# Five late gathers of a PEER layer made by two instructions each, of 126 and of 2 rows

## The chip, the cores and the metric

The kernel runs on one core of one Trainium2 chip. The metric is the device time in microseconds of one launch, the median of the runs. The core has TensorE (matrix products), VectorE, ScalarE, GpSimd (POOL, which also issues the gathers) and SyncE (SP, which issues the plain transfers), and 16 DMA engines that move the data.

## The reference, cut to what matters

One decoder layer on 512 tokens of 1024 float32 values: a mixer of two kinds of attention, then a feed-forward part called PEER. Only PEER's end bears on this change:

```python
def peer_ffn(h, w_q, keys1, keys2, u_tab, v_tab):
    ...
    # each token: 8 heads choose 16 of 16384 experts each -> 128 expert ids and gates
    expert_id = jnp.take_along_axis(cand_id, pos, axis=-1)
    gate = jax.nn.softmax(top_score, axis=-1)
    ...
    def block(args):
        xb, idb, gb = args
        u_sel = u_tab[idb].astype(jnp.float32)
        act = jax.nn.gelu(jnp.einsum('tkd,td->tk', u_sel, xb.astype(jnp.float32)), approximate=False)
        return jnp.einsum('tk,tkd->td', gb * act, v_tab[idb].astype(jnp.float32))
```

Each token needs 128 rows of the table `u` and 128 rows of the table `v`, 4 KB each: 512 x 128 x 8 KB = 537 MB to gather.

## The kernel before, in words

The 512 tokens are four tiles of 128, one token on each partition. Work item n, from 0 to 511, is expert choice n % 128 of tile n // 128. For each item the 128 tokens' rows are gathered by one indirect DMA of POOL: 128 rows, one to each partition, whose table indices are the column `eid[...][:, c:c+1]`.

The first 288 items (`PAIRS`) gather a row of `u` and, later, a row of `v` from two tables. The last 224 items gather both at once, as one row of 8 KB from the joined table `peer_uv` (`gather_pair`, line 729). The prediction counts these items from 0 to 223. The last four of them (`SINGLE` and on, rows 220 to 223) are gathered in halves again: `u` first (line 731), and `v` after all of `u` (line 749).

VectorE forms for each item the dot product of the `u` half with the token (line 1759), in the order of the items, after its slot's semaphore has counted 16 for each gather into it. Four items make a quad. ScalarE applies the gelu to a quad's four dot products (line 1325). VectorE then scales the quad's weights (`scale_quad`, line 1745) when n - PAIRS is 1 modulo 4, just after the dot product of that item, for the quad before the one that item belongs to: so two items after the quad's own last. ScalarE spreads the four weights to four diagonal matrices (`spread_quad`, line 1333). TensorE multiplies these with the `v` halves and adds to the output in PSUM (`quad_rows`, line 1070): 16 recorded matrix products to a quad, and with them the slots come free (`v_free`). POOL waits for its slot's release before it gathers again. There are 18 slots (`PAIR_KB`), and `pair_slots` gives each item a slot, the count of gathers into it so far, and the release to wait for. After the last quad the output is copied out of PSUM (lines 1365 and 1777) and stored.

The order on each engine is written out by hand in one loop over n for each engine. The choice of experts for later heads is spread over the same loops (`choose`); the last head's ids are written by VectorE at line 1691 (link 11). SP's last work is the stores of the four tiles (line 630).

Of the kernel before, what the change touches and what calls it, by code (L numbers as in the profile page):

```python
# [11 lines left out]
U32 = mybir.dt.uint32  # L12

P = 128
D = 1024
T = 512
NT = T // P
# [9 lines left out]
PH, NKEYS, HALF, TOPK = 8, 128, 128, 16  # L27
KEY_BITS = 7
NS = 2 * PH
SEL = PH * TOPK  # L30
# [68 lines left out]
QUAD_ROWS = 9  # L99
SINGLE = NT * SEL - QUAD  # L100
HEAD_SOFT = 6
SOFT = {UK * (k + 1) - SOFT_BEFORE: k for k in range(PAIRS // UK)}


# [23 lines left out]
def pair_slots():  # L128

    free = {}  # L130
    for a in range(5):
        free[13 + a] = max(CONSUMED["v", n] for n in range(PAIRS) if n % 10 in (2 * a, 2 * a + 1))
    out, turns = {}, [0] * len(PAIR_KB)
    for n in range(PAIRS, NT * SEL):
        p = n - PAIRS
        slot = p if p < 13 else min(free, key=free.get)
        turns[slot] += 1
        out[n] = slot, turns[slot], free.get(slot, 0)
        free[slot] = CONSUMED["pair", n]
    return out  # L140


PAIR_AT = pair_slots()


# [183 lines left out]
def layer_kernel(nc, x, norm1_g, w_in, w_ab, sb_q_norm_g, sb_k_norm_g, sb_out_norm_g, gdn_conv_w, gdn_a_log,  # L329
# [20 lines left out]
    with ExitStack() as ctx:  # L350
# [8 lines left out]
        def at(kb, *shape):  # L359

            n = math.prod(shape)
            o = int(kb * KB)
            v = arena[:, o:o + n]
            if len(shape) == 2:
                v = v.rearrange("p (a b) -> p a b", a=shape[0])
            elif len(shape) == 3:
                v = v.rearrange("p (a b c) -> p a b c", a=shape[0], b=shape[1])
            return v
# [38 lines left out]
        def of_tiles(i0, i1, i2, i3):  # L407
# [19 lines left out]
        pair_row = [at(k, 2 * D) for k in PAIR_KB]  # L427
# [6 lines left out]
        eid = [at(89 + 0.5 * i, SEL).bitcast(U32) for i in range(2)]  # L434
# [12 lines left out]
        differ = at(99, 2 * TOPK * TOPK).bitcast(U32).rearrange("p (a m n) -> p a m n", a=2, m=TOPK)  # L447
        g2b = at(106, D)
        diag_w = [at(106 + 2 * i, QUAD, P) for i in range(2)]
        quad_w = [at(94.8125 + 0.0625 * i, QUAD) for i in range(2)]  # L450

        qs = [at(110, NS, P), at(122, NS, P)]
# [29 lines left out]
        pair_in = [sem(f"pair_in{i}") for i in range(len(PAIR_KB))]  # L482
# [5 lines left out]
        s = {n: sem(n) for n in (  # L488
            "ident_rdy", "consts", "g1_in", "par_in", "wab_in", "wout_in", "wo_part", "wq_in", "keys_in", "g2_in",
            "xss_rdy", "diag_rdy", "conv_done", "silu_done", "gsq_rdy", "rs_rdy", "gate_dve", "gate_act",  # L490
            "sq_rdy", "snorm", "qd_rdy", "decT_add", "dec_rdy", "s_rdy", "on_rdy", "osq_rdy", "osn_rdy",
            "l_rdy", "sp_rdy", "r_ps",
            "h2_rdy", "h2p_rdy", "e_out", "u_free", "v_free",
            "linked", "weighed", "gel_rdy", "z_clear", "e_head", "recip", "gel4", "scaled", "spread", "y_half", "y_out", "last_out", "stored")}

        def filled(kind, t, i=0, slot=0):

# [22 lines left out]
        def linked(t, h, link):  # L520

            return s["linked"], CHOICES.index((t, h)) * LINKS + link + 1
# [32 lines left out]
        @block.sync  # L555
        def _(sp):
            def w_block(g, b):
                block_ = BLOCK_COL[BLOCKS[g][b // 2]] // WCOLS + b % 2
                slot = b % WRING[g]
                if b >= WRING[g]:  # L560
                    sp.wait_ge(*filled("proj", g, 2 * (b - WRING[g]) + 1))
                sp.dma_start(wbuf[g][slot], w_in[block_]).then_inc(w_block_in[g][slot], 16)

            for t in range(GT):
                sp.dma_start(xs[:, t], x_d[:, t]).then_inc(x_in[t], 16)
            w_block(0, 0)
            sp.dma_start(g1c[:], norm1_g).then_inc(s["g1_in"], 16)
            sp.dma_start(wab, w_ab).then_inc(s["wab_in"], 16)
            for dst, src in pars:
                sp.dma_start(dst, src).then_inc(s["par_in"], 16)  # L570
            for b in range(1, NBLK):
                w_block(0, b)


            for t in range(GT, NT):
                sp.dma_start(xs[:, t], x_d[:, t]).then_inc(x_in[t], 16)


            for c in range(5, DC):
                sp.dma_start(w_out_s[0][c], w_out_d[:, c]).then_inc(s["wout_in"], 16)  # L580
            sp.wait_ge(*filled("y", 0, NL - 1))
            sp.wait_ge(*filled("y", 1, NL - 1))
            for t in range(GT):
                sp.wait_ge(*read("qk", t))
            for c in range(5):
                sp.dma_start(w_out_s[0][c], w_out_d[:, c]).then_inc(s["wout_in"], 16)
            sp.wait_ge(*filled("proj", 0, NUNIT - 1))
            sp.wait_ge(*filled("sback", 1, 0))
            for half in range(2):
                for c in range(DC):  # L590
                    sp.dma_start(w_q_h[half][c], w_q_d[:, c, half * NS // 2 * HALF:(half + 1) * NS // 2 * HALF]).then_inc(s["wq_in"], 16)
            sp.dma_start(keysT, keys_t[0].rearrange("a d n -> d a n")).then_inc(s["keys_in"], 16)
            sp.wait_ge(*filled("os", 0))
            sp.dma_start(g2b, norm2_g[0].partition_broadcast(P)).then_inc(s["g2_in"], 16)


            sp.wait_ge(*filled("q", 1, 3))
            for b in range(NBLK):
                w_block(1, b)
            sp.wait_ge(*filled("ss", 1, 1))  # L600
            sp.dma_start(w_out_s[1][2], w_out_d[:, 2]).then_inc(s["wout_in"], 16)
            for t in range(GT, NT):
                sp.wait_ge(*filled("y", t, NL - 1))
                sp.wait_ge(*read("qk", t))
            for c in (3, 4):
                sp.dma_start(w_out_s[1][c], w_out_d[:, c]).then_inc(s["wout_in"], 16)
            sp.wait_ge(*filled("mk", 3))
            sp.wait_ge(*filled("mv", 3))
            for c in range(5, DC):
                sp.dma_start(w_out_s[1][c], w_out_d[:, c]).then_inc(s["wout_in"], 16)  # L610
            sp.wait_ge(*filled("os", 3))
            for c in (0, 1):
                sp.dma_start(w_out_s[1][c], w_out_d[:, c]).then_inc(s["wout_in"], 16)
            sp.wait_ge(*read("st", 3))
            sp.wait_ge(s["on_rdy"], NT)
            for c in (0, 1, 2, 6):
                sp.dma_start(w_q_s[c], w_q_d[:, c]).then_inc(s["wq_in"], 16)
            sp.wait_ge(*filled("mix", 3, 1))
            sp.dma_start(keysT, keys_t[0].rearrange("a d n -> d a n")).then_inc(s["keys_in"], 16)
            sp.wait_ge(*filled("wo", 3, 1))  # L620
            for c in (3, 4, 5, 7):
                sp.dma_start(w_q_s[c], w_q_d[:, c]).then_inc(s["wq_in"], 16)

            for i in range(NT):

                for half in range(2 if i < NT - 1 else 1):
                    cols = slice(half * 512, (half + 1) * 512)
                    sp.wait_ge(s["y_out"], 2 * i + half + 1)
                    for q in range(NQ):
                        sp.dma_start(out_d[q * UK:(q + 1) * UK, i, cols], xs[q::NQ, i, cols]).then_inc(s["stored"], 16)  # L630
            sp.wait_ge(s["stored"], 16 * 2 * NQ * NT)

        @block.gpsimd
        def _(pool):
# [21 lines left out]
            for lv in range(NL):  # L656
                z = 1 << lv
                n = P // (2 * z)
# [54 lines left out]
            def gather_pair(n):  # L713

                i, c = divmod(n, SEL)
                slot, _, free = PAIR_AT[n]
                if c % TOPK == 0:
                    pool.wait_ge(*linked(i, c // TOPK, 11))
                if n == PAIRS:
                    pool.wait_ge(*filled("s", NT - 1, 3))  # L720
                elif n == PAIRS + 1:
                    pool.wait_ge(*filled("q", NT - 1, 3))
                elif 9 <= n - PAIRS < 13:
                    pool.wait_ge(s["u_free"], PAIRS - UB + 2 * (n - PAIRS - 9) + 2)
                if free:
                    pool.wait_ge(s["v_free"], free)
                which = bass.IndirectOffsetOnAxis(ap=eid[i % 2][:, c:c + 1], axis=0)
                if n < SINGLE:
                    pool.indirect_dma_start(pair_row[slot], None, peer_uv, which).then_inc(pair_in[slot], 16)  # L729
                else:  # L730
                    pool.indirect_dma_start(pair_row[slot][:, 0:D], None, u_d, which).then_inc(pair_in[slot], 16)
# [15 lines left out]
            for n in range(SINGLE, NT * SEL):  # L747
                i, c = divmod(n, SEL)
# [346 lines left out]
        def _(act):  # L1095
# [242 lines left out]
            for n in range(NT * SEL + 1):  # L1338
# [15 lines left out]
                if n == (NT - 1) * SEL + QUAD_ROWS + 2:  # L1354
                    finish(NT - 2)
                if (n + HEAD_SOFT) % TOPK == 0 and PAIRS <= n + HEAD_SOFT < NT * SEL:
                    soft_head((n + HEAD_SOFT - PAIRS) // TOPK)
                if n in SOFT:
                    soft(SOFT[n])
# [451 lines left out]
```

## Time and profile before

| | |
|---|---|
| Median of 3 runs | 1782.14 us (1781.15 to 1792.28) |
| The profiled execution's own time | 1786.11 us |
| Its span, first to last instruction | 1784.4 us |
| TensorE, VectorE, ScalarE busy | 1404.0, 1045.6, 348.7 us |
| POOL busy | 778.0 us |
| DMA | 599.48 MB, mean 336 GB/s |
| The chain that ended last, by engine | PE 41%, DMA 28%, issue 10%, VectorE 8% |

Times in the rows are microseconds from the start of the span. The busy time of an engine is an average over stages with different limits, so the end of the kernel is read by itself: what each engine did in the last 60 us, and what it waited for.

### The profile page before, as it was taken

The page shows a single profiled execution, that of the slowest core. Times are in us where ns is not written, and L with a number is a line of the kernel's source. Part 1 is how long each engine was busy: PE and PEld are TensorE (multiplying, and loading weights), DVE is VectorE, ACT ScalarE, POOL GpSimd, SP SyncE. Part 2 cuts the span into 40 slices and gives each one's busy share as a digit, 9 for nine tenths or more (in the row PEclk, how much of TensorE's full clock was granted, in tenths as well). Part 3 has the DMA queues.
Part 4 walks back from the last instruction along what each step waited for, and adds up shares of the span by engine and source line. Part 5 has one row for each costly group of instructions (what it writes and reads, how often), then busy time and mean ns, then how long its engine had stood idle before and what let it go on. Part 6 is the DMA issues. An engine that isn't in the chain of part 4 may idle for free.

```text
span 1784.4 us, 17811 instructions
## 1 busy us (share of the span) xinstructions
PE 1404.0 (79%) x5996; PEld 818.5 (46%) x5996; DVE 1045.6 (59%) x2838; ACT 348.7 (20%) x784; POOL 778.0 (44%) x847
## 2 busy tenths in 40 slices
PE   7999888578868988685766768768787787877777
PEld 6898567554435655473321546112233333333333
DVE  4623369255654587875765636454465666666653
ACT  3322321110324231101100001011122212222121
POOL 3000026255546556655655465655443243333331
PEclk9999999778779889867887779669999899899899
DMA  4223638579979999998999998999999999999995
GB/s 146 93 95 121 245 122 296 220 288 403 378 286 346 338 403 390 334 332 323 412 402 411 348 336 316 367 416 418 417 422 421 421 421 423 420 422 421 421 421 223
DMA packets 130315, 599.48 MB, mean 336 GB/s; under 512 B 15920, under 2 KB 15920, under 8 KB 97456
## 3 DMA queue, kind: packets, MB, share of 16 engines
q0 software_dynamic: 115776, 536.92, 76.3%
q1 hardware_dynamic: 14256, 61.15, 9.0%
q8 instruction: 48, 0.79, 0.2%
q14 instruction: 43, 0.35, 0.1%
q10 hardware_dynamic: 192, 0.26, 0.0%
HBM read 596.18 MB, written 2.10 MB: 335 GB/s over the span
## 4 chain that ended last, share of the span: by engine, by line
PE 41%; DMA 28%; issue 10%; DVE 8%; another core or an unknown queue 6%; ACT 3%; POOL 2%; DVEq 1%; ACTq 0%; SPq 0%; POOLq 0%
DMA arena<-in_peer_uv,arena 19%; PE psum L1070 7%; DMA arena<-in_peer_v,arena 7%; PE psum L1014 7%; PE psum L1051 5%; PE psum L775 5%; DVE arena L1759 3%; PE psum L773 2%; PE psum L995 1%; PE psum L893 1%; PE psum L876 1%; PE psum L886 1%; POOL arena L709 1%; PE psum L824 1%
## 5 line engine op out<-in xcount | busy, mean ns | idle before, releaser
L1759 DVE CUSTOM_DVE_ANT_0 arena<-arena,psum 128x1024 f32<-128x1024 f32 x512 | 622.9, 1218 | 378.3 <-DMA arena<-in_peer_uv,arena 228.1
L1070 PE MATMUL psum<-arena 128*128 128x512 f32 x896 | 436.9, 645 | 96.5 <-ACT arena L1333 96.5
L697 POOL DMA_INDIRECT arena<-in_peer_u,arena x288 | 274.5, 953 | 394.7 <-PE psum L838 226.5
L709 POOL DMA_INDIRECT arena<-in_peer_v,arena x288 | 272.2, 945 | 240.0 <-PE psum L1051 113.1
L729 POOL DMA_INDIRECT arena<-in_peer_uv,arena x220 | 206.8, 940 | 323.8 <-PE psum L1070 285.5
L1051 PE MATMUL psum<-arena 128*32 128x512 f32 x1152 | 261.4, 744 | 105.5 <-DMA arena<-in_peer_v,arena 65.7
L1070 PEld LDWEIGHTS psum<-arena 128*128 128x128 f32 x896 | 180.4, 207 | 356.8 <-issue 223.0
L1051 PEld LDWEIGHTS psum<-arena 128*32 128x32 f32 x1152 | 44.8, 123 | 267.1 <-issue 145.0
L1014 PE MATMUL psum<-arena 128*128 128x128 f32 x1024 | 134.1, 289 | 40.5 <-issue 39.4
L1014 PEld LDWEIGHTS psum<-arena 128*128 128x128 f32 x1024 | 126.6, 203 | 51.9 <-issue 51.8
L1333 ACT ACTIVATE arena<-arena 128x128 f32<-128x128 f32 x224 | 71.9, 392 | 308.1 <-DVE arena L1745 279.0
L775 PE MATMUL psum<-arena 128*128 128x256 f32 x512 | 124.8, 401 | 3.2 <-issue 2.3
L775 PEld LDWEIGHTS psum<-arena 128*128 128x128 f32 x512 | 100.6, 201 | 25.6 <-issue 9.8
L773 PE MATMUL psum<-arena 128*128 128x256 f32 x384 | 89.7, 392 | 4.3 <-ACT arena L1127 4.3
L773 PEld LDWEIGHTS psum<-arena 128*128 128x128 f32 x384 | 74.0, 196 | 21.4 <-issue 6.7
L995 PE MATMUL psum<-arena 128*128 128x512 f32 x96 | 46.7, 645 | 1.0 <-issue 1.0
L1271 ACT COPY arena<-psum 128x512 f32<-128x512 f32 x16 | 9.4, 587 | 180.3 <-PE psum L1014 106.6
L1325 ACT ACTIVATE arena<-arena 128x4 f32<-128x4 f32 x56 | 11.6, 208 | 165.9 <-DVE arena L1759 165.9
L1759 DVE DVE_READ_ACCUMULATOR2_ANT arena<- 128x1 f32 x512 | 43.6, 85 | 0.0
L1503 DVE SCALAR_TENSOR_TENSOR arena<-psum,arena 128x512 f32<-128x512 f32 (+1 forms) x22 | 14.1, 644 | 44.7 <-ACT arena L1158 34.6
L1426 DVE SCALAR_TENSOR_TENSOR arena<-arena,cwc 128x256 f32<-128x256 f32 x72 | 34.9, 485 | 5.6 <-issue 0.2
L810 PE MATMUL psum<-arena,ident 128*128 128x128 f32 (+2 forms) x44 | 13.2, 385 | 25.2 <-ACT arena L1163 17.1
(243 smaller groups left out, 1414.8 us busy)
## 6 DMA issues: line engine op xcount, KB each, us to landing
arena<-in_w_in SPq DMA_DIRECT2D x28, 1024.0 KB, 4.9
arena<-in_w_out SPq DMA_DIRECT2D x16, 512.0 KB
arena<-in_peer_w_q SPq DMA_DIRECT2D x16, 512.0 KB
arena<-in_peer_w_q SPq DMA_DIRECT2D x8, 1024.0 KB
arena<-in_peer_u,arena POOLq DMA_INDIRECT x292, 6.4
arena<-in_peer_v,arena POOLq DMA_INDIRECT x292, 21.5
arena<-in_peer_uv,arena POOLq DMA_INDIRECT x220, 27.8
arena<-in_x SPq DMA_DIRECT2D x4, 512.0 KB, 5.2
```

The lines of the kernel that those rows point to most:

```text
L697: pool.indirect_dma_start(row, None, u_d, bass.IndirectOffsetOnAxis(ap=eid[i % 2][:, c:c + 1], axis=0)).then_inc(landed, 16)
L709: pool.indirect_dma_start(row, None, v_d, bass.IndirectOffsetOnAxis(ap=eidT[k % (2 * PH // UH)][:, at_:at_ + 1], axis=0)).then_inc(landed, 16)
L729: pool.indirect_dma_start(pair_row[slot], None, peer_uv, which).then_inc(pair_in[slot], 16)
L773: mm = pe.matmul(ps[:, 0:TG], w[:, dc, k * P:(k + 1) * P], hT[g][:, dc], start=dc == 0, stop=dc == DC - 1)
L775: mm = pe.matmul(ps[:, 0:WCOLS], hT[g][:, dc, k * P:(k + 1) * P], w[:, dc], start=dc == 0, stop=dc == DC - 1)
L995: mm = pe.matmul(ps, mixT[t][:, c], w_out_s[t // GT][c][:, i * 512:(i + 1) * 512], start=c == 0, stop=c == DC - 1)
L1014: mm = pe.matmul(ps[:, j % 4 * P:(j % 4 + 1) * P], w[:, at_ * HALF:(at_ + 1) * HALF], h2T[t][:, c], start=c == 0, stop=c == DC - 1)
L1051: mm = pe.matmul(bank[6 + half][group * UK:(group + 1) * UK], zrows[k % 2][:, z0:z0 + ZW], row[:, half * 512:(half + 1) * 512], start=Fals ...
L1070: mm = pe.matmul(bank[y_bank[i][half]], diag_w[q % 2][:, j], row[:, D + half * 512:D + (half + 1) * 512], start=False, stop=c == SEL - 1, ...
L1333: ins = act.activation(diag_w[q % 2][:, j], swap, ACT.Copy, scale=quad_w[q % 2][:, j:j + 1])
L1426: ins = dve.scalar_tensor_tensor(c, r[:, j:j + TG], w[:, j:j + 1], c, ALU.mult, ALU.add)
L1759: dve.tensor_tensor_reduce(row, row, h2p[i], 1.0, 0.0, ALU.mult, ALU.add, dots[:, c:c + 1]).then_inc(s["u_free"], 1)
```

## The change

The last five items that are gathered as whole pairs (rows 215 to 219) are gathered by two indirect DMAs each: one for partitions 0 to 125, one for partitions 126 and 127. [...] Each of the two DMAs counts 16 on the slot's semaphore, so the slot's count goes up by 2.

```diff
+RELIEF = {SINGLE - 5 + j: 126 for j in range(5)}
...
-        turns[slot] += 1
+        turns[slot] += 2 if n in RELIEF else 1
...
+        low_id = at(94.9375, TOPK).bitcast(U32)
...
             for i in range(NT):
 
+                if i == NT - 1:
+                    sp.wait_ge(*linked(i, PH - 1, 11))
+                    for n in RELIEF:
+                        low, c = P - RELIEF[n], n % SEL
+                        sp.dma_start(low_id[0:low, c % TOPK:c % TOPK + 1], eid[i % 2][P - low:, c:c + 1]).then_inc(s["low_in"], 16)
...
-                if n < SINGLE:
+                if n in RELIEF:
+                    top_, k = RELIEF[n], c - (SEL - TOPK)
+                    first, low = eid[i % 2][0:top_, c:c + 1], low_id[0:P - top_, k:k + 1]
+                    if n == min(RELIEF):
+                        pool.wait_ge(s["low_in"], 16 * len(RELIEF))
+                    pool.indirect_dma_start(pair_row[slot][0:top_], None, peer_uv, bass.IndirectOffsetOnAxis(ap=first, axis=0)
+                                            ).then_inc(pair_in[slot], 16)
+                    pool.indirect_dma_start(pair_row[slot][top_:], None, peer_uv, bass.IndirectOffsetOnAxis(ap=low, axis=0)
+                                            ).then_inc(pair_in[slot], 16)
+                elif n < SINGLE:
                     pool.indirect_dma_start(pair_row[slot], None, peer_uv, which).then_inc(pair_in[slot], 16)
```

## Rows read from the trace of the kernel before

**Rows 1.** The page by 40 slices: DMA busy tenths, GB/s
```profile
DMA  4223638579979999998999998999999999999995
GB/s 146 93 95 121 245 122 296 220 288 403 378 286 346 338 403 390 334 332 323 412 402 411 348 336 316 367 416 418 417 422 421 421 421 423 420 422 421 421 421 223
```

**Rows 2.** The chain of waits, 1500 to 1784: start, length, what
```profile
1726.07 27.96 DMA arena<-in_peer_uv,arena
...
1756.80 22.58 PE psum L1070 x48
```

**Rows 3.** Timeline of VectorE, 1740 to 1770: start, length, instruction, [idle before <- releaser]
```profile
1746.55 1.22 DVE L1759 CUSTOM_DVE_ANT_0 arena<-arena,psum 128x1024 f32<-128x1024 f32 x1 [1.13 <-issue]
...
1749.05 1.22 DVE L1759 CUSTOM_DVE_ANT_0 arena<-arena,psum 128x1024 f32<-128x1024 f32 x1 [1.27 <-DMA arena<-in_peer_uv,arena]
...
1754.06 1.22 DVE L1759 CUSTOM_DVE_ANT_0 arena<-arena,psum 128x1024 f32<-128x1024 f32 x1 [1.29 <-DMA arena<-in_peer_uv,arena]
...
1759.04 1.22 DVE L1759 CUSTOM_DVE_ANT_0 arena<-arena,psum 128x1024 f32<-128x1024 f32 x1 [1.26 <-DMA arena<-in_peer_uv,arena]
...
1760.32 1.22 DVE L1759 CUSTOM_DVE_ANT_0 arena<-arena,psum 128x1024 f32<-128x1024 f32 x1
...
1761.59 1.22 DVE L1759 CUSTOM_DVE_ANT_0 arena<-arena,psum 128x1024 f32<-128x1024 f32 x1
```

**Rows 4.** Timeline of ScalarE, 1744 to 1770
```profile
1755.46 1.28 ACT L1333 ACTIVATE arena<-arena 128x128 f32<-128x128 f32 x4 [4.94 <-DVE arena L1745]
...
1762.98 1.28 ACT L1333 ACTIVATE arena<-arena 128x128 f32<-128x128 f32 x4 [2.47 <-DVE arena L1745]
```

**Rows 5.** Timeline of TensorE, 1715 to 1784
```profile
1736.83 8.83 PE L1070 MATMUL psum<-arena 128*128 128x512 f32 x16 [2.79 <-ACT arena L1333]
1746.79 7.13 PE L1070 MATMUL psum<-arena 128*128 128x512 f32 x16 [1.13 <-ACT arena L1333]
1756.80 22.56 PE L1070 MATMUL psum<-arena 128*128 128x512 f32 x48 [2.87 <-ACT arena L1333]
```

**Rows 6.** Windows at the end: length, busy by engine, granted clock, DMA share, GB/s
```profile
1755.00:1760.00 5.00, 3.21 (x6) 1.46 (x7) 2.61 (x6) 1.28 (x4) 0.00 (x0) 0.82 1.03 410
1760.00:1762.00 2.00, 2.00 (x4) 0.76 (x3) 1.91 (x5) 0.21 (x1) 0.00 (x0) 0.59 0.89 348
1762.00:1763.00 1.00, 1.00 (x4) 0.49 (x3) 1.00 (x4) 0.02 (x1) 0.00 (x0) 1.00 0.29 119
1763.00:1765.00 2.00, 2.00 (x6) 0.84 (x5) 2.00 (x3) 1.27 (x4) 0.00 (x0) 1.00 0.12 49
1765.00:1768.50 3.50, 3.50 (x10) 1.55 (x9) 0.48 (x3) 1.49 (x5) 0.00 (x0) 1.00 0.06 26
1768.50:1770.00 1.50, 1.50 (x5) 0.73 (x4) 0.00 (x0) 0.00 (x0) 0.00 (x0) 1.00 0.00 0
```

**Rows 7.** DMA queues, 1755 to 1770: packets, MB, share of 16 engines
```profile
q8 instruction: 1, 0.02, 0.5%
```

**Rows 8.** Timeline of POOL, 1718 to 1750, and line 729's landings from 1400 on
```profile
1722.64 0.94 POOL L729 DMA_INDIRECT arena<-in_peer_uv,arena  x1 [0.92 <-PE psum L1070]
...
1730.88 0.94 POOL L729 DMA_INDIRECT arena<-in_peer_uv,arena  x1 [0.78 <-PE psum L1070]
...
1740.04 0.94 POOL L731 DMA_INDIRECT arena<-in_peer_u,arena  x1 [4.78 <-PE psum L1070]
...
1743.75 0.94 POOL L749 DMA_INDIRECT arena<-in_peer_v,arena  x1 [0.30 <-issue]
...
DMA to landing us min/median/max: 23.2/28.0/31.7
```

**Rows 9.** Small loads on the page (us to landing); lines 1691 (late) and 630
```profile
sgc<-in_sb_q_norm_g SPq DMA_DIRECT2D x2, 0.2 KB, 5.3
...
L1691 DVE SCALAR_TENSOR_TENSOR arena<-arena x5: 169/171/172, 1533.5 to 1674.6; 128x16 uint32<-128x16 f32 x5
...
L630 SPq DMA_DIRECT2D out<-arena x28: 146/594/1304, 924.5 to 1780.9; - x28
```

More of the change, by code:

```diff
@@ L493, in layer_kernel @@
             "h2_rdy", "h2p_rdy", "e_out", "u_free", "v_free",
-            "linked", "weighed", "gel_rdy", "z_clear", "e_head", "recip", "gel4", "scaled", "spread", "y_half", "y_out", "last_out", "stored")}
+            "linked", "weighed", "gel_rdy", "z_clear", "e_head", "recip", "gel4", "scaled", "spread", "low_in", "y_half", "y_out", "last_out", "stored")}
         def filled(kind, t, i=0, slot=0):
```

## The prediction

> **What bounds the kernel now.** I read the page by slices first: from the ninth slice on most slices, and in the last sixteen nearly all, show transfers in nine tenths or more and about 420 GB/s [rows 1]. So the late part is bound by the gathers. The chain of waits that ended last says where that stops: a gather issued at 1726.07 us is on it for 27.96 us, and from 1756.80 TensorE alone for 22.58 us [rows 2]. Only what moves that start moves the end.
>
> I count the rows of pairs from 0 to 223. The last eight dot products of VectorE start from 1746.55 (row 214) over 1754.06 (row 217), 1759.04 (row 219, the last pair) to the halves: 1760.32 (row 220) and 1761.59 (row 221) [rows 3]. Up to row 219 each waits for its landing; from row 215 (1749.05) to row 219 these are (1759.04 - 1749.05) / 4 = 2.50 us apart, the time of one gather. From row 220 they follow each other at 1.28 us with no idle time. A quad's weights are scaled two rows after its own last row. So quad 53 (rows 212 to 215) hangs on row 217, quad 54 on row 221. ScalarE spreads the weights from 1755.46 and 1762.98 for 1.28 us [rows 4]. TensorE's stretches are quad 52 (1746.79, 7.13 us, so done at 1753.92), an idle 2.87 us, then quads 53 to 55 without a gap from 1756.80 for 22.56 us [rows 5]. Quad 53 therefore starts 2.74 us after row 217's dot product starts, and at best it could start at 1753.92. A relief of the gathers can **win at most 2.88 us**, because quad 52 hangs on row 213, which isn't changed.
>
> Is row 217 late for all engines of the transfers, or for one? The windows at the end answer [rows 6]. Sixteen engines are full until 1760; in 1762 to 1763 the share is 0.29, then 0.12 for 2 us (two of sixteen), then 0.06 for 3.5 us: one engine, at 26 GB/s, ends alone at about 1768.5. Of the two, one was held by an instruction fetch: one packet of 0.02 MB in this stretch, 0.5% of 16 engines over 15 us, 1.2 us of one engine [rows 7]. So **one engine trails** the others by 3.5 us (if the second's end at 1765 counts) to 5.5 us (the fourteen's at about 1763). All sixteen were equally full before, and every gather waits for its last share, so I take row 217 to have been complete on the others at 1754.06 less 3.5 to 5.5, that is 1748.6 to 1750.6.
>
> **The change part by part.**
> *The split.* A gather of 128 rows of 8 KB takes 2.50 us, so an engine with 8 rows needs 0.31 us for each (26 GB/s gives 0.31 us too). No row shows how 126 rows are shared out. 126 is 14 times 9: I take fourteen engines with 9 rows, two with none, and the 2-row gather giving one row to each of these two. Each split then takes 7 x 0.31 = 2.18 us from each of the two and adds 0.31 us to the fourteen. Whether the trailing engine is among the two, no row says. The five splits have 14 + 2 shares each, so the same pair is left out all five times or the error is of one kind all five times; I take it that the trailing engine is in the pair, a choice and not a reading.
> Row 217 is the third split. Trailing engine: 1754.06 - 3 x 2.18 = 1747.5. Others: 1748.6 to 1750.6 plus 3 x 0.31 = 1749.5 to 1751.5. VectorE itself comes no sooner than row 214's 1746.55 + 3 x 1.28 = 1750.4. So row 217's dot product starts at 1750.4 to 1751.5, quad 53 is ready at 1753.1 to 1754.2, and TensorE is free at 1753.92. It starts at 1753.9 to 1754.2: **2.6 to 2.9 us sooner; I take 2.8**, as most of the span of the lag is capped by quad 52.
> *What is late next.* Quad 54 hangs on row 221: 1761.59 - (3.5 to 5.5) + 5 x 0.31 = 1757.6 to 1759.7, ready 2.67 us later (1762.98 + 1.28 - 1761.59), at 1760.3 to 1762.3. [...] Quad 55's data lie an engine's 3.5 us and more ahead. After that TensorE runs without a gap, and the tail is 48 matrix products as before.
> *POOL.* Five more issues. One takes 0.94 us with 0.30 between issues that wait for nothing [rows 8]. The nearest row for one of 2 rows is that of 128: bounds 0 and 0.94 us, and I take 0.94. A split then costs 0.94 + 0.30 + 0.94 = 2.18 us and the next follows 0.30 us on, so from 1722.64 row 219 starts at 1732.6 at the latest, not at 1730.88, and its second issue ends at 1734.7, 3.8 us after the only one started before; row 220 follows at 1735.0, and row 222 waits for a release at 1740.04 in any case. Queued behind these issues are the last half gathers only. A gather is issued 28.0 us (23.2 at least) before it lands, and the leading engines are 5.5 us ahead, so a slip of 4 us is hidden by over 17 us of queued transfers: nothing. Were the cover gone, it would be the 4 us.
> *SP and the five loads of ids.* The last ids are written at 1674.6 [rows 9]; SP then issues five loads of two 4-byte elements, and POOL waits for them ahead of row 215, at 1722.64. Price: from 5.3 us (0.2 KB loads at the start) up to the 28.0 us of a loaded queue, with 0.6 us for each issue (its line 630, median 594 ns): ready at 1706 at the latest, 16 us of slack. Behind SP's wait stands only the last output, due at 1779. The ten elements are next to no bytes: nothing.
> *Semaphores.* VectorE's wait on five slots becomes 32 counts in place of 16: the last share is the same event as above. Nothing on PE, ACT or VectorE is added.
> [...] The half gathers follow at 1.28 us for half of 2.50, so a completion for every gather costs at most 0.03 us here [rows 3]; two for each split would be under 0.2 us in all. [...]
>
> **Sum.** 0 (POOL, SP) - 2.8 = -2.8 us. The profiled execution took 1786.11 us beside its span of 1784.4, so it becomes 1783.3. The median of the runs, 1782.14, lies 3.97 below it; with the same step it is **1779.3 us**.
>
> **Rivals.**
> *Slower: the trailing engine isn't in the pair.* It gets 9 rows for 8. Row 217 then lands 3 x 0.31 = 0.93 us later, quad 53 starts at 1757.73, and quad 54's 1.56 us hide behind TensorE: +0.9, 1783.1 us. It decides with the one engine's place. For it: nothing shows the place, and every added row falls on the engine that is last. Against: nothing but the choice above. [...] No row numbers the engines.
> *The change doesn't do what it says: 126 rows go to all sixteen.* Fifteen shares of 8 and one of 6, the 2 rows elsewhere. If the trailing engine has the short share, row 217 comes 3 x 2 x 0.31 = 1.87 us sooner (1780.3); if not, 0 to 0.93 later. Against it: the gathers seen give equal shares, as 14 times 9 would; for it: all sixteen are full in every row seen.
> *No change.* Either the added completions of small gathers eat the gain, or the release of row 217 passes to another engine that also trails: 1782.1. The second engine's end at 1765 speaks for it, the fetch against it.
>
> **How the numbers follow.** Forecast 0.60; slower by 0.9: 0.20; all sixteen 0.10; no change 0.10. The forecast's own range is 1777.5 to 1782.2: the gain of 1.6 to 2.9 us and one stretch at half clock more or less in the tail, 1.7 us. The runs before lay from 1781.15 to 1792.28 and the profiled one 3.97 us above the median, so a median can sit a few us off: I give it 3.4 us above the slower rival and 3.3 us below the forecast, **1776.0 to 1786.5**. Under 1% (17.8 us), about what a measurement of this kernel tells from no change, lies every case: faster by more 0.01, within 0.97, slower by more 0.02 (an unseen stall of POOL).
>
> **What would show each step.** Right: TensorE's last but one gap (2.87 us) is gone and one stretch of 64 products starts near 1746.8; row 217's dot product starts at 1750.4 to 1751.5; the lone engine's 3.5 us at a share of 0.06 vanish and the share falls from full to nothing within 3 us; POOL shows 10 issues at the split lines of about 0.94 us and no wait for the ids. Wrong: a gap of 3.8 us before the last stretch and a lone tail longer by 1.6 us (the rival), a lone tail about 3 us shorter (all sixteen), a wait of POOL over 20 us.

## The result and the profile after

The changed kernel takes 1804.25 us (median of 17 runs) against 1782.14 us for the kernel before; the ratio of the runs compared is **1.0129, 95% interval 1.0100 to 1.0158**: 1.3% slower. The prediction had said 1779.3 us, 1776.0 to 1786.5. The profiled execution took 1796.27 us, its span is 1794.5.

The runs of the kernel before spread from 1763.95 to 1801.48 us, and the two profiled executions reach the last rows at different times, so the end is counted from the start of row 211's dot product, the last one that isn't disturbed. Before, in VectorE's timeline, that was here:

```profile
1739.09 1.22 DVE L1759 CUSTOM_DVE_ANT_0 arena<-arena,psum 128x1024 f32<-128x1024 f32 x1 [1.26 <-DMA arena<-in_peer_uv,arena]
```

The end of the span, 1784.4, is 45.3 us later. After, VectorE's rows 211, 212, 217 and 219 (start, length, instruction, idle time before and its releaser):

```profile
1728.45 1.22 DVE L1775 CUSTOM_DVE_ANT_0 arena<-arena,psum 128x1024 f32<-128x1024 f32 x1 [1.26 <-DMA arena<-in_peer_uv,arena]
...
1733.29 1.22 DVE L1775 CUSTOM_DVE_ANT_0 arena<-arena,psum 128x1024 f32<-128x1024 f32 x1 [3.61 <-DMA arena<-in_peer_uv,arena]
...
1759.16 1.22 DVE L1775 CUSTOM_DVE_ANT_0 arena<-arena,psum 128x1024 f32<-128x1024 f32 x1 [3.88 <-DMA arena<-in_peer_uv,arena]
...
1768.81 1.22 DVE L1775 CUSTOM_DVE_ANT_0 arena<-arena,psum 128x1024 f32<-128x1024 f32 x1 [3.55 <-DMA arena<-in_peer_uv,arena]
```

From row 212 to 219 the rows come (1768.81 - 1733.29) / 7 = 5.07 us apart, twice the 2.50 of [rows 3]. Rows 212 to 214 are whole gathers, and late too. From row 211 to the end it is 1794.5 - 1728.45 = 66.1 us: 20.8 us more than before, which is about the whole 1.3% (23 us). Of these, 20.4 lie between rows 211 and 219 (40.36 us against 19.95), and the rest of the tail is as it was. TensorE, whose longest gap was 2.87 us [rows 5], now waits for the landings:

```profile
1726.22 7.13 PE L1086 MATMUL psum<-arena 128*128 128x512 f32 x16 [1.12 <-ACT arena L1349]
1741.72 9.89 PE L1086 MATMUL psum<-arena 128*128 128x512 f32 x16 [8.36 <-ACT arena L1349]
1761.90 10.03 PE L1086 MATMUL psum<-arena 128*128 128x512 f32 x16 [10.30 <-ACT arena L1349]
1773.83 15.70 PE L1086 MATMUL psum<-arena 128*128 128x512 f32 x32 [1.90 <-ACT arena L1349]
```

Windows over the end (length, busy time of PE, PEld, DVE, ACT and POOL, granted clock, DMA share, GB/s) name the cause's place:

```profile
1717.00:1727.00 10.00, 8.88 (x18) 3.74 (x17) 5.18 (x11) 1.49 (x5) 5.86 (x7) 0.85 1.01 422
...
1736.00:1746.00 10.00, 4.28 (x5) 1.85 (x6) 2.59 (x5) 1.28 (x4) 0.11 (x1) 0.55 1.01 222
...
1752.00:1757.00 5.00, 0.00 (x0) 0.00 (x0) 1.23 (x2) 0.00 (x0) 0.00 (x0) 0.71 0.87 217
...
1762.00:1766.00 4.00, 4.00 (x5) 1.73 (x6) 1.23 (x2) 0.00 (x0) 0.00 (x0) 0.50 0.91 334
...
1770.00:1778.00 8.00, 6.10 (x11) 2.38 (x10) 4.97 (x12) 2.98 (x10) 0.00 (x0) 0.79 0.06 26
```

The share stays at 1.01 while the rate falls from 422 to 222 GB/s: **all sixteen engines are still busy, and each row of 8 KB takes twice as long** (16 x 8192 B / 222 GB/s = 0.59 us, not 0.31). So the queue hasn't run dry. From 1752 to 1766 the share lies between 0.87 and 0.91, near fourteen sixteenths (0.875): two engines have nothing left by then. That fits the prediction's shares, nine rows to each of fourteen engines and one to each of the same two, five times. The last line is the lone engine of [rows 6]. It is alone for some 8 us, where it was 3.5.

POOL (first pair of issues, and the last) issued the ten gathers. Ahead of the first of them it waits for SP's five copies of two ids each into `low_id`, but its 0.81 us idle there ended with a slot's release, not with the copies:

```profile
1710.33 0.99 POOL L740 DMA_INDIRECT arena<-in_peer_uv,arena  x1 [0.81 <-PE psum L1086]
1711.63 0.89 POOL L742 DMA_INDIRECT arena<-in_peer_uv,arena  x1 [0.31 <-issue]
...
1723.85 0.89 POOL L742 DMA_INDIRECT arena<-in_peer_uv,arena  x1 [0.30 <-issue]
```

In the chain of waits this last issue stands with its landing, which took 44.94 us where one took 27.96 [rows 2]:

```profile
1723.85 44.94 DMA arena<-in_peer_uv,arena
```

### The profile page after: what moved, and what is told of

Its sections match the earlier page's. It is cut to its first block, busy times and chain, and to the rows that moved or that the text cites. A ratio compares the mean times of both kernels' runs of the same rounds, so it can differ in the third digit from the quotient of the medians.

```text
span 1794.5 us, 17822 instructions
## 1 busy us (share of the span) xinstructions
PE 1399.9 (78%) x5996; PEld 821.3 (46%) x5996; DVE 1045.1 (58%) x2838; ACT 348.5 (19%) x784; POOL 783.5 (44%) x852
## 4 chain that ended last, share of the span: by engine, by line
PE 40%; DMA 29%; issue 9%; DVE 8%; another core or an unknown queue 6%; ACT 4%; POOL 2%; DVEq 1%; ACTq 0%; SPq 0%; POOLq 0%
DMA arena<-in_peer_uv,arena 20%; PE psum L1086 8%; PE psum L1030 7%; DMA arena<-in_peer_v,arena 7%; PE psum L1067 5%; PE psum L791 5%; PE psum L789 3%; DVE arena L1775 3%; DMA arena<-in_peer_u,arena 2%; PE psum L1038 1%; PE psum L840 1%; PE psum L842 1%; PE psum L831 1%; PE psum L997 1%
## 5 line engine op out<-in xcount | busy, mean ns | idle before, releaser
L1086 PE MATMUL psum<-arena 128*128 128x512 f32 x896 | 443.2, 653 | 110.7 <-ACT arena L1349 110.7
L1086 PEld LDWEIGHTS psum<-arena 128*128 128x128 f32 x896 | 182.6, 209 | 375.0 <-issue 227.2
L745 POOL DMA_INDIRECT arena<-in_peer_uv,arena x215 | 202.5, 942 | 317.0 <-PE psum L1086 282.6
L1067 PE MATMUL psum<-arena 128*32 128x512 f32 x1152 | 244.4, 729 | 89.5 <-DMA arena<-in_peer_v,arena 65.9
L1030 PEld LDWEIGHTS psum<-arena 128*128 128x128 f32 x1024 | 126.9, 203 | 50.6 <-issue 50.4
L791 PEld LDWEIGHTS psum<-arena 128*128 128x128 f32 x512 | 99.4, 199 | 28.7 <-issue 9.8
L789 PEld LDWEIGHTS psum<-arena 128*128 128x128 f32 x384 | 75.5, 200 | 23.7 <-issue 8.8
L1011 PE MATMUL psum<-arena 128*128 128x512 f32 x96 | 47.6, 655 | 6.3 <-issue 6.3
L1011 PEld LDWEIGHTS psum<-arena 128*128 128x128 f32 x96 | 20.3, 216 | 34.4 <-issue 34.3
```

The source lines that it names most:

```text
L789: mm = pe.matmul(ps[:, 0:TG], w[:, dc, k * P:(k + 1) * P], hT[g][:, dc], start=dc == 0, stop=dc == DC - 1)
L791: mm = pe.matmul(ps[:, 0:WCOLS], hT[g][:, dc, k * P:(k + 1) * P], w[:, dc], start=dc == 0, stop=dc == DC - 1)
L1011: mm = pe.matmul(ps, mixT[t][:, c], w_out_s[t // GT][c][:, i * 512:(i + 1) * 512], start=c == 0, stop=c == DC - 1)
L1030: mm = pe.matmul(ps[:, j % 4 * P:(j % 4 + 1) * P], w[:, at_ * HALF:(at_ + 1) * HALF], h2T[t][:, c], start=c == 0, stop=c == DC - 1)
L1067: mm = pe.matmul(bank[6 + half][group * UK:(group + 1) * UK], zrows[k % 2][:, z0:z0 + ZW], row[:, half * 512:(half + 1) * 512], start=Fals ...
L1086: mm = pe.matmul(bank[y_bank[i][half]], diag_w[q % 2][:, j], row[:, D + half * 512:D + (half + 1) * 512], start=False, stop=c == SEL - 1, ...
```

## The experiments

Two theories at the start. **Shape or place:** gathers of other than the usual 128 rows lie badly on the destination's partitions, so that engines get in each other's way. **Instructions:** the tiny second gather, POOL's extra issues or the wait for the ids cost the time. Each ratio below is against runs of the kernel before made beside it. Each time from row 211 to the end is of one profiled execution; in the three kernels that should be alike in it (before, extra2b, evenodd) it is 45.3, 44.9 and 44.3 us, so less than 1 us of difference says nothing.

### Gathers alone, of several numbers of rows (micro)

All of the layer is left out; what stands is this loop, with `ids` from an iota:

```diff
+PHASES = [([(0, 128)], 20), ([(0, 126)], 20), ([(0, 126), (126, 2)], 20), ([(0, 112)], 20), ([(0, 112), (112, 16)], 20),
+          ([(0, 64), (64, 64)], 20), ([(0, 64)], 20), ([(0, 120)], 20), ([(0, 96)], 20), ([(0, 32)], 20), ([(0, 2)], 20), ([(0, 128)], 20)]
+for k, (parts, items) in enumerate(PHASES):
+    for n in range(items):
+        for first, rows in parts:
+            pool.indirect_dma_start(arena[first:first + rows, n], None, peer_uv, ...).then_inc(landed[k], 16)
+    pool.wait_ge(landed[k], 16 * items * len(parts))
```

> Leaves the whole layer out: POOL gathers rows of 8 KB of the joined table by fixed indices, 20 items to a phase, each phase waiting for its landings: 128 rows; 126; 126 and 2; 112; 112 and 16; 64 and 64; 64; 120; 96; 32; 2; 128 again. The theory that a gather whose rows aren't the usual 128 spoils the way the engines' shares lie on the destination's partitions (shape) expects about 420 GB/s at 128 rows, near 225 GB/s at 126 and at 126 and 2, and tells by 112, 96, 64 (multiples of 16) and 120 whether it is the count or the place. The theory that the tiny second gather stalls the engines expects 126 rows alone near 420 and only 126 and 2 slow.

Windows inside the phases (length, POOL busy, clock, DMA share, GB/s), in order: 128 rows; 126; 126 and 2; 112; 112 and 16; 64 and 64; 64; 120; 96.

```profile
25.00:65.00 40.00, 13.53 (x15) 1.00 1.01 423
80.00:160.00 80.00, 13.59 (x14) 1.00 1.02 221
175.00:235.00 60.00, 30.60 (x34) 1.00 0.91 296
250.00:320.00 70.00, 11.72 (x13) 1.00 1.01 228
330.00:400.00 70.00, 30.57 (x35) 1.00 1.01 265
415.00:495.00 80.00, 29.32 (x33) 1.00 1.02 224
510.00:550.00 40.00, 12.58 (x15) 1.00 1.02 207
565.00:640.00 75.00, 13.00 (x14) 1.00 1.01 225
655.00:705.00 50.00, 12.69 (x14) 1.00 1.01 263
```

128 rows run at 423 GB/s and 126 rows alone at 221. The 2-row gathers don't make it worse (296 with them; the expectation had said near 225). Multiples of 16 are no better (112: 228; 64: 207). 32 rows gave 207, 128 rows again at the end 421, and the gathers of 2 rows 14, at a share of 0.06. The tiny gather falls as the cause; the count of engines too, since the share is full at 112 and 64 rows.

### In the layer: 126 rows alone (only126)

The 2-row gathers are left out, so tokens 126 and 127 of the tile use old rows for five items.

```diff
-        turns[slot] += 2 if n in RELIEF else 1
+        turns[slot] += 1
...
-                    pool.indirect_dma_start(pair_row[slot][top_:], None, peer_uv, bass.IndirectOffsetOnAxis(ap=low, axis=0)
-                                            ).then_inc(pair_in[slot], 16)
```

> The five items gather rows 0 to 125 alone; the gathers of 2 rows are left out, so two tokens use old rows. Shape theory: the five gathers land about 5 us apart as in the changed kernel (2.5 before), +20 us in all, 1.3% slower than before. Theory of the 2-row gather: 2.5 us apart and the time of before. Theory of POOL's extra issues: as before too.

Ratio 1.0113 (1.0077 to 1.0148). VectorE's rows 211, 212 and 219:

```profile
1743.19 1.22 DVE L1773 CUSTOM_DVE_ANT_0 arena<-arena,psum 128x1024 f32<-128x1024 f32 x1 [1.44 <-DMA arena<-in_peer_uv,arena]
1748.50 1.22 DVE L1773 CUSTOM_DVE_ANT_0 arena<-arena,psum 128x1024 f32<-128x1024 f32 x1 [4.07 <-DMA arena<-in_peer_uv,arena]
...
1784.51 1.22 DVE L1773 CUSTOM_DVE_ANT_0 arena<-arena,psum 128x1024 f32<-128x1024 f32 x1 [3.40 <-DMA arena<-in_peer_uv,arena]
```

41.3 us from row 211 to row 219, and 65.3 us to the end at 1808.5. The loss is whole without any 2-row gather.

### Whole gathers with 2-row gathers beside them (extra2, extra2b)

```diff
                     pool.indirect_dma_start(pair_row[slot], None, peer_uv, which).then_inc(pair_in[slot], 16)
+                    if n in EXTRA:
+                        k = 2 * EXTRA.index(n)
+                        pool.indirect_dma_start(spare[k:k + 2], None, peer_uv, ...eid[i % 2][0:2, c:c + 1]...).then_inc(s["extra_in"], 16)
```

The first form, extra2, used `spare[0:2]` for all five, and POOL waited for each to land before it issued the next.

> The kernel before, its five gathers whole, each followed by a gather of 2 rows into a spare place (one more row for two engines each time). Shape theory: rows 215 to 219 land 2.5 us apart, within 2 us of before. Theory of the 2-row gather: about 5 us apart, +20 us. Theory of POOL's issues: the same slips of issue as in the changed kernel, so its whole loss.

It gave 1.0036 (0.9998 to 1.0075), but by a fault of the experiment: the wait queued the next gathers behind a landing (25.14 us idle), and the share fell to 0.33 in the last stretch below. It says nothing of the two theories; it shows what a wait of POOL in this place does.

```profile
1748.14 0.87 POOL L736 DMA_INDIRECT arena<-in_peer_uv,arena  x1 [25.14 <-DMA arena<-in_peer_uv,arena]
```

```profile
1742.00:1752.00 10.00, 7.21 (x17) 2.96 (x16) 5.05 (x9) 1.48 (x5) 2.69 (x3) 1.00 0.33 117
```

The second form has the wait out:

> The kernel before with its five late gathers whole, each followed by a gather of 2 rows into spare rows of its own, with no wait of POOL for them (the run extra2 made POOL wait for each and let the queue run dry). Theory of the place: rows 215 to 219 land 2.5 us apart and the time is that of before within 0.4%. Theory of the 2-row gather: about 5 us apart and +20 us.

Ratio 1.0002 (0.9956 to 1.0049). Rows 211, 215 and 219 in VectorE's timeline:

```profile
1729.54 1.22 DVE L1766 CUSTOM_DVE_ANT_0 arena<-arena,psum 128x1024 f32<-128x1024 f32 x1 [1.25 <-issue]
...
1739.52 1.22 DVE L1766 CUSTOM_DVE_ANT_0 arena<-arena,psum 128x1024 f32<-128x1024 f32 x1 [1.26 <-DMA arena<-in_peer_uv,arena]
...
1750.04 1.22 DVE L1766 CUSTOM_DVE_ANT_0 arena<-arena,psum 128x1024 f32<-128x1024 f32 x1 [1.27 <-DMA arena<-in_peer_uv,arena]
```

10.5 us for four rows, against 9.99 before: five 2-row gathers cost 0.5 us of landings, and nothing at the end (44.9 us from row 211 to 1774.4).

### 112 and 16 rows (split112)

```diff
-RELIEF = {SINGLE - 5 + j: 126 for j in range(5)}
+RELIEF = {SINGLE - 5 + j: 112 for j in range(5)}
```

> The same five items in 112 and 16 rows: sixteen shares of 7 and of 1 rows, so every engine keeps its 8 rows. If the loss is the count of engines (14 in place of 16), it goes: 2.5 us apart, time of before. [...]

Ratio 1.0074 (1.0037 to 1.0110); 1798.3 - 1737.01 = 61.3 us from row 211 to the end, 16.0 more than before. From 1739 to 1763 the share is 1.01 at 215 GB/s. All engines work, and the loss stays: the number of engines isn't the cause.

```profile
1737.01 1.22 DVE L1775 CUSTOM_DVE_ANT_0 arena<-arena,psum 128x1024 f32<-128x1024 f32 x1 [1.30 <-DMA arena<-in_peer_uv,arena]
```

### One split in place of five (one_last)

```diff
-RELIEF = {SINGLE - 5 + j: 126 for j in range(5)}
+RELIEF = {SINGLE - 1: 126}
```

> Only row 219 is split into 126 and 2 rows. Theory of the place: the loss follows the number of rows gathered so; five cost 20.7 us from row 211 to the end, so one costs about 4 us there, +0.2%, and row 219 lands some 5 us after row 218. A fixed cost (the wait for the ids, the first odd gather) would leave most of the 20 us.

Ratio 1.0033 (0.9997 to 1.0069). Rows 211, 216, 217 and 219:

```profile
1737.71 1.22 DVE L1775 CUSTOM_DVE_ANT_0 arena<-arena,psum 128x1024 f32<-128x1024 f32 x1 [1.26 <-DMA arena<-in_peer_uv,arena]
...
1752.58 1.22 DVE L1775 CUSTOM_DVE_ANT_0 arena<-arena,psum 128x1024 f32<-128x1024 f32 x1 [3.60 <-DMA arena<-in_peer_uv,arena]
1756.91 1.22 DVE L1775 CUSTOM_DVE_ANT_0 arena<-arena,psum 128x1024 f32<-128x1024 f32 x1 [3.10 <-DMA arena<-in_peer_uv,arena]
...
1764.68 1.22 DVE L1775 CUSTOM_DVE_ANT_0 arena<-arena,psum 128x1024 f32<-128x1024 f32 x1 [3.97 <-DMA arena<-in_peer_uv,arena]
```

51.0 us from row 211 to the end at 1788.7, 5.7 more than before, so one costs more than a fifth of five (4.2). Row 219 itself lands 5.2 us after row 218, as expected. The surprise is where the rest is: rows 216 and 217, which are whole, come late, 3.60 and 3.10 us idle before them. The rate falls just when row 215 has landed (311 GB/s from 1747 to 1748, 176 in the next us). If the split gather of row 219 is what slows the transfers, then some engines are at it while the one that trails still has three whole rows, some 7.5 us, before it. The prediction had the others 3.5 to 5.5 us ahead. That was too little for the first of them: in the kernel before the share falls from 1760.5 on, 8 us before the last engine's end at 1768.5:

```profile
1760.50:1761.00 0.50, 0.50 (x2) 0.29 (x1) 0.50 (x1) 0.01 (x1) 0.00 (x0) 0.50 0.91 361
```

From 1745 to 1757 the rate is 267 GB/s at a share of 1.02. That the slow gather holds up the trailing engine's whole gathers is my reading of these together; the trace doesn't tell the engines apart. The same reading fits rows 212 to 214 in the changed kernel, in only126 and in split112: in all three the rate falls as row 211 lands, three whole rows before the first split.

### The number kept, the place changed (micro2, micro3)

The same loop with a step between the destination's partitions, `arena[first:first + rows * step:step, n]`, then with rows of 16 KB.

> Leaves the whole layer out: gathers of 8 KB rows as in the first such kernel, with the places of the rows changed and not only their number (rows x step of the destination's partitions): 128x1; 16x1; 16x4; 16x8; 16x1 from partition 64; 32x4; 48x1; 64x2; 8x1; 8x8; 124x1; 127x1; 128x1. [...] Theory of the number (any gather that isn't 128 rows runs at half rate): about 200 GB/s for all with 16 engines in them, whatever the step.

The small gathers of 8 KB rows were bound by POOL's issue: 16 rows gave 112 to 117 GB/s at any step, 8 rows 55, as one issue in 1.14 us (0.84 and 0.30 idle) allows, so nothing on the place can be read from them. Two others are not bound so: 48 neighbours, and 64 rows two apart.

```profile
205.00:255.00 50.00, 13.89 (x16) 1.00 1.02 141
263.00:286.00 23.00, 14.64 (x17) 1.00 0.99 401
```

64 rows two apart run at 401 GB/s, 64 neighbours at 207 above. The number of rows is the same, so for 64 rows it's the place.

Of the last phases, 8 rows 8 apart were bound by the issue too (53 GB/s), and ten gathers of 124 neighbours ran at 177 GB/s (345 to 385). The four gathers of 127 neighbours show how rows are shared out. While three were in flight, and then with the fourth alone:

```profile
424.00:456.00 32.00, 0.00 (x0) 1.00 0.19 78
472.00:504.00 32.00, 0.00 (x0) 1.00 0.06 27
```

Three engines of sixteen are busy, then one. So a gather of 127 rows lies on a single engine (127 x 8192 B / 27 GB/s = 38.5 us), and the next gather on another one. How rows are shared out is shown no further than that. The fourteen engines that the prediction took for 126 rows stay its estimate; they fit the shares in micro too, 0.91 with a 2-row gather behind each, if the same two stay nearly idle then, and 1.02 for 126 rows alone, if the fourteen aren't always the same.

> Leaves the whole layer out; gathers as before it, now with rows of 16 KB too, so that POOL's issue no longer sets the rate of the small ones: 128 (8 KB); 64 even and 64 odd; 64 low and 64 high neighbours; 128 one at a time; 126 one at a time; then with 16 KB rows: 16 neighbours; 16 four apart; 16 eight apart; 32 neighbours; 32 four apart; 128; 126. [...] Theory of the number: 16 and 32 rows the same at any step.

In order: 64 even and 64 odd (8 KB rows); 64 low and 64 high; then 16 KB rows: 16 neighbours; 16 four apart; 16 eight apart; 32 neighbours; 32 four apart; 128; 126.

```profile
80.00:120.00 40.00, 29.71 (x34) 1.00 1.01 418
135.00:220.00 85.00, 30.03 (x34) 1.00 1.02 224
...
300.00:318.00 18.00, 5.28 (x7) 1.00 1.01 108
326.00:336.00 10.00, 5.73 (x7) 1.00 0.98 211
342.00:352.00 10.00, 5.33 (x7) 1.00 0.98 210
358.00:378.00 20.00, 5.15 (x6) 1.00 1.01 205
386.00:397.00 11.00, 5.75 (x7) 1.00 0.96 374
405.00:445.00 40.00, 4.88 (x6) 1.00 1.01 430
460.00:540.00 80.00, 3.29 (x4) 1.00 1.00 217
```

A quarter, three times a half, nearly all: 108, 211, 210, 205 and 374 of 430 GB/s, with the DMA share between 0.96 and 1.01 in each. With the number kept the rate changes with the place: 16 rows get 108 as neighbours and 211 and 210 four and eight apart, 32 rows 205 as neighbours and 374 four apart. The theory of the number, the same at any step, falls. More neighbours don't bring more either: 48 ran at 141 where 32 ran at 205 to 207. What it is about the place that sets the rate was not shown; no run tells the engines apart. One thing more was measured. With POOL waiting for each gather, a whole one holds it 4.82 us and one of 126 rows 5.06 (one of each shown; the others are near them but for one of 5.79):

```profile
235.39 0.94 POOL L55 DMA_INDIRECT arena<-in_peer_uv,ids  x1 [4.82 <-DMA arena<-in_peer_uv,ids]
...
277.03 0.98 POOL L55 DMA_INDIRECT arena<-in_peer_uv,ids  x1 [5.06 <-DMA arena<-in_peer_uv,ids]
```

So a gather of 126 rows is nearly as fast as a whole one when it is alone, and half as fast when many are queued. The 0.24 us are about the ninth row at the old 0.31 us; at 0.59 us a row it would be 2.8 us more. Engines that get in each other's way only with several gathers under way would do this. No run shows how, so why 126 neighbours are slow stays a theory.

### The layer with even and odd partitions (evenodd)

```diff
...
+                    for odd in range(2):
+                        k = 2 * RELIEF[n] + odd
+                        pool.indirect_dma_start(pair_row[slot][odd::2], None, peer_uv,
+                                                bass.IndirectOffsetOnAxis(ap=low_id[0:P // 2, k:k + 1], axis=0)).then_inc(pair_in[slot], 16)
```

SP copies ten columns of 64 ids for it, and POOL waits for them.

> The same five items in two gathers of 64 rows each, of the even and of the odd partitions, with ids copied by SP for both. It has all that the changed kernel has (ten gathers, copies, POOL's wait, 32 counts), only the rows lie otherwise. Theory of the place: 64 rows two apart ran at 383 GB/s against 207 for 64 neighbours, so rows 215 to 219 land at most 2.7 us apart and the end takes 45.3 us from row 211's start, the kernel's time within 0.4% of before. Theory of the number of rows or instructions: 4 to 5 us apart, +14 to +20 us.

Ratio 1.0012 (0.9972 to 1.0051). Rows 211 and 219, 19.98 us apart, and 44.3 us from row 211 to the end at 1782.9:

```profile
1738.61 1.22 DVE L1773 CUSTOM_DVE_ANT_0 arena<-arena,psum 128x1024 f32<-128x1024 f32 x1 [1.25 <-DMA arena<-in_peer_uv,arena]
...
1758.59 1.22 DVE L1773 CUSTOM_DVE_ANT_0 arena<-arena,psum 128x1024 f32<-128x1024 f32 x1 [1.27 <-DMA arena<-in_peer_uv,arena]
```

Ten instructions, the ids, the wait and the double counts are all there, and nothing is lost. **So none of them makes the 20 us; how the rows are dealt out to the gathers does.** This kernel and the changed one differ in the number of rows to a gather as well as in their place. With the number kept, the two forms of 64 and 64 in micro3 differ in the place alone: 418 and 224 GB/s. That the place is also what slows 126 and 112 neighbours follows from these by analogy; no run varies the place at 126 rows.

### The ceiling, without any split (soon)

```diff
-                if n > PAIRS + QUAD and (n - PAIRS) % QUAD == 1:
+                if n > PAIRS + QUAD and (n - PAIRS) % QUAD == 1 and n < SOON + 2:
                     scale_quad((n - PAIRS) // QUAD - 1)
-            scale_quad(QUADS - 1)
+                if n >= SOON and (n - PAIRS) % QUAD == QUAD - 1:
+                    scale_quad((n - PAIRS) // QUAD)
```

`SOON` is 16 items from the end.

> The kernel before, with no gather split; the last four quads' weights are scaled right after their own last row and not two rows later. It tests the ceiling of 2.9 us of the prediction: TensorE's last stretch hangs on row 217. Quad 53 is then ready after row 215, at 1752.3 in the times of before, quad 54 after row 219 at 1762.3. If that reading holds, the time from the start of row 211's dot product to the end falls from 45.3 us by 2 to 3 us; the runs' medians, 0.15% apart, may not show it. If the end hangs on something else, it stays at 45.3.

1777.9 - 1734.31 = 43.6 us from row 211, 1.7 less than before: a little under the 2 to 3 expected, and only 0.7 less than evenodd's 44.3. TensorE's last stretch now starts 3.09 us after row 219's dot product (1754.28), as expected for quad 54. It is 1.5 us longer for running in part at half clock (granted 0.50 from 1757 to 1760; 15.48 us for two quads, against 14.00 in extra2b); the stretch of before was so by about as much (granted 0.50 from 1759 to 1761; 22.56 us for three, against 7.13 and 14.00). In the runs' times the gain isn't resolved: 0.9974 (0.9939 to 1.0009).

```profile
1757.37 15.48 PE L1071 MATMUL psum<-arena 128*128 128x512 f32 x32 [2.75 <-ACT arena L1334]
```

## Why the prediction was wrong

- **The split's price failed.** "Each split then takes 7 x 0.31 = 2.18 us from each of the two and adds 0.31 us to the fourteen": the 0.31 us for a row came from whole gathers alone. At 126 rows it measured 0.59. Nine rows at that price are 5.3 us, near the 5.07 seen. I bounded how the rows might be shared out, and each of my cases, the rival on the slower side too, kept the 0.31. No row of before shows a late gather of another shape, so the rate was an unknown cost, and it stood in the sum without a bound.
- **The choice of the trailing engine failed too.** It was said not to be a reading. Had the engine been in the pair, 35 rows, 10.9 us even at the old price, would have gone from it and the lone tail with them; it is about 8 us long, where the rival had expected 1.6 more than before. The share of 0.87 to 0.91 from 1752 on says that a pair was relieved, and ended early; the tail says that the trailing engine wasn't in it. The 8 us also hold what it lost to the others.
- **The lag was read too short.** 3.5 to 5.5 us hold for most of the engines; the first end up to 8 us ahead (the share falls from 1760.5). It changes little in the sum, which quad 52 caps, but it would explain how whole gathers already on their way were held up.
- **POOL was right.** The issues take 0.98 and 0.89 us (taken: 0.94 and 0.94). The last one starts 13.5 us after the first (the prediction's steps give 11.2; POOL once waited 2.62 us for a slot), and the transfers stay full meanwhile. POOL didn't wait for the ids.
- **The small gathers cost little.** Two completions to a split were priced at under 0.2 us in all; extra2b measured 0.5 us for five 2-row gathers beside whole ones. That is too little to eat the 2.8 us, as the rival of no change had it. The place of the rows on the partitions I had not weighed.
- **The ceiling** of 2.9 us for anything that only makes the gathers earlier was not contradicted: with quad 53 and 54 ready sooner, by another way, the end of one profiled execution came 1.7 us sooner. So by its own reckoning the change could have won at most 0.16%, less than the runs can tell.
- **The range** missed since it was built on sums of 0.31 us. Its 1.7 us for a stretch at half clock are the 8.83 us less 7.13 of [rows 5]; the granted clock was 0.81 in the first (0.50 from 1738 to 1741) and 1.00 in the second. The 0.02 for slower by over 1% was what happened, but not for the reason given there, a stall of POOL.

## What to carry to other kernels

Price a transfer of a new shape as unknown, from the full rate (423 GB/s) down to that of one engine (27, as 127 rows had it), and measure it by itself before a sum rests on it. A gather of 128 partitions is not 128 separate rows: taking away two of them halved the rate of queued gathers (423 to 221 GB/s), and whole ones in flight beside them came as late (rows 212 to 214 in the changed kernel, with 3.61 us idle before row 212). If a gather must be made in parts, parts that each step over the whole range of partitions (even and odd) kept the rate, 418 GB/s; neighbours, 64 low and 64 high, ran at 224.

## What was unexpected of the hardware

- Queued gathers of 8 KB rows: 423 GB/s at 128 rows, 221 at 126, 225 at 120, 228 at 112, 263 at 96, 207 at 64 neighbours, 401 at 64 rows two apart. DMA share 0.99 to 1.02 in all: the share of busy time says nothing of this loss.
- A gather of 127 rows ran on one engine, at 27 GB/s.
- 126 rows with a 2-row gather behind each ran faster (296 GB/s) than 126 rows alone (221). The DMA share was 0.91, not 1.02, as if with the 2-row gather the same two engines were left nearly idle each time. Whether that is why wasn't tested.
- With one odd gather, whole gathers issued before it come late (one_last: 3.60 and 3.10 us idle before rows 216 and 217, where it is 1.26 before row 211). That some engines run up to three gathers ahead of others would explain it.
